# The v product with the activations held in TensorE and the v rows streamed, and the sample tokens' v rows gathered

**Trace summary.** One profiled execution on the slowest core, in us unless ns is written; L12 is line 12 of the kernel. 1 busy time (PEld: TensorE's weight loads), 2 busy tenths in 40 slices (PEclk: granted clock), 3 DMA queues, 4 the chain that ended last, 5 costly groups with the idle time before them and its releaser, 6 DMA issues.

```text
span 2292.1 us, 39123 instructions
## 1 busy us (share of the span) xinstructions
PE 2217.9 (97%) x16867; PEld 2098.8 (92%) x16867; DVE 1460.4 (64%) x1980; ACT 848.1 (37%) x765; POOL 18.6 (1%) x60
## 2 busy tenths in 40 slices
PE   5799999999999999999999999999999999999997
PEld 0377788799999999999999999999999999999996
DVE  3336675643788877899994334466566666665668
ACT  0222442332334344554544333333333333333333
POOL 0000000000000000000000000000000000000000
PEclk8899999999999999999999999999999999999998
DMA  9987668766355554665666556656566555555542
GB/s 399 393 325 308 267 255 329 300 231 257 129 180 198 189 186 169 220 236 213 211 217 223 187 210 218 237 212 207 206 224 225 208 205 206 204 206 206 206 163 81
DMA packets 112139, 518.42 MB, mean 226 GB/s; under 512 B 8464, under 2 KB 45712, under 8 KB 54672
## 3 DMA queue, kind: packets, MB, share of 16 engines
q1 hardware_dynamic: 65904, 432.71, 51.4%
q10 hardware_dynamic: 45968, 82.17, 9.9%
q0 software_dynamic: 144, 1.73, 0.2%
HBM read 474.28 MB, written 41.99 MB: 225 GB/s over the span
## 4 chain that ended last, share of the span: by engine, by line
PE 90%; DMA 5%; DVE 3%; ACTq 1%; ACT 1%; issue 0%; SPq 0%; DVEq 0%
PE ps L1491 15%; PE ps L1492 15%; PE ps L1497 15%; PE ps L1757 11%; PE ps L1765 11%; PE ps L1758 11%; DMA raw<-in_w_stream_dram 3%; PE ps L1531 3%; PE ps L1728 2%; PE ps L1571 2%; DMA x<-in_w_stream_dram 2%; PE ps L1572 2%; PE ps L1578 2%; DVE w_lo L616 1%; ACTq L1388 1%; PE ps L1704 0%
## 5 line engine op out<-in xcount | busy, mean ns | idle before, releaser
L1491 PE MATMUL ps<-act_hi,w_hi 128*128 128x288 f32 x2624 | 713.3, 299 | 1.6 <-ACT w_hi L1185 1.6
L1492 PE MATMUL ps<-act_lo,w_hi 128*128 128x288 f32 x2624 | 706.7, 296 | 0.0
L616 DVE TENSOR_TENSOR w_lo<-raw,w_hi 128x2048 fp32r<-128x2048 f32 x196 | 448.6, 2289 | 304.2 <-ACT w_hi L1185 299.1
L1757 PE MATMUL ps<-gw_hi,w_hi 128*128 128x288 f32 x2048 | 546.9, 295 | 2.1 <-ACT w_hi L1185 2.1
L1758 PE MATMUL ps<-gw_lo,w_hi 128*128 128x288 f32 x2048 | 546.3, 295 | 0.0
L1491 PEld LDWEIGHTS ps<-act_hi,w_hi 128*128 128x128 f32 x2624 | 494.0, 188 | 22.1 <-issue 21.7
L1185 ACT ACTIVATE w_hi<-raw 128x2048 fp32r<-128x2048 f32 x212 | 405.9, 1915 | 258.6 <-DMA raw<-in_w_stream_dram 121.1
L1492 PEld LDWEIGHTS ps<-act_lo,w_hi 128*128 128x128 f32 x2624 | 493.7, 188 | 0.3
L1757 PEld LDWEIGHTS ps<-gw_hi,w_hi 128*128 128x128 f32 x2048 | 385.9, 188 | 2.3 <-ACT w_hi L1185 2.3
L1758 PEld LDWEIGHTS ps<-gw_lo,w_hi 128*128 128x128 f32 x2048 | 385.2, 188 | 0.0
L1497 PE MATMUL ps<-act_hi,w_lo 128*128 128x288 f32 x2624 | 373.9, 295 | 0.0
(11 more groups left out here) (195 smaller groups left out, 1367.1 us busy)
## 6 DMA issues: line engine op xcount, KB each, us to landing
raw<-in_w_stream_dram SPq DMA_DIRECT2D x372, 1024.0 KB, 4.9
x<-in_w_stream_dram SPq DMA_DIRECT2D x32, 1024.0 KB, 7.8
gelus<-acc ACTq DMA_DIRECT2D x16, 1152.0 KB, 5.7
gates_dense<-mix ACTq DMA_DIRECT2D x18, 1024.0 KB, 7.9
gates_in<-gates_dense ACTq DMA_DIRECT2D x16, 1152.0 KB, 8.2
act_hi<-gelus ACTq DMA_DIRECT2D x15, 1152.0 KB, 11.8
mix<-in_w_stream_dram SPq DMA_DIRECT2D x4, 1024.0 KB, 9.0
x<-in_x_dram ACTq DMA_DIRECT2D x1, 2304.0 KB, 15.3
```

Source lines behind the costliest of these rows:

```text
L616: V.tensor_tensor(w_lo[:, s, :], raw_of(u), w_hi[:, s, :].bitcast(F), ALU.subtract).then_inc(lo_ready, 1)
L1491: mm(bank(b, T), w_hi[:, s, w], act_hi[:, c, :], start=c == 0, stop=False)
L1492: n = mm(bank(b, T), w_hi[:, s, w], act_lo[:, c, :], start=False, stop=False)
L1757: mm(bank(2 + b, T), w_hi[:, s, w], gw_hi[:, par, e, :], start=e == 0, stop=False)
```

**Starting point.**

| what | value |
| --- | --- |
| time, median of 3 runs | 2298.72 us |
| lowest and highest run | 2295.55 and 2301.34 us |
| span of the profiled execution | 2292.1 us |
| TensorE matmul, busy | 2217.9 us (97%), 16867 instructions |
| VectorE, busy | 1460.4 us (64%) |
| ScalarE, busy | 848.1 us (37%) |
| GpSimd, busy | 18.6 us (1%) |
| read from and written to HBM | 474.28 MB and 41.99 MB |
| share of TensorE in the chain that ended last | 90% |

**Computes.**

```python
def peer(h, wq, keys, eu, ev):
    ...
    eidx = jnp.take_along_axis(cidx, sel, axis=-1)
    gates = jax.nn.softmax(top, axis=-1)
    ...
    def block(args):
        xb, ib, wb = args
        act = jax.nn.gelu(jnp.einsum('td,ted->te', xb, eu[ib]))
        return jnp.einsum('te,ted->td', wb * act, ev[ib])
```

**Change tried.** In the v stage the gate products (`gw_hi`, `gw_lo`, 128 experts by 128 tokens) become the stationary operand, and 512 columns of v stream past them. Tokens lie on the output's partitions, two blocks of 128, so the stage handles the 256 prompt tokens alone. A unit of v now holds two blocks of 256 columns of four expert groups (half of the group's eight), so two units make one set of 512 output columns. The result is turned back by 32 transposes in the last group. For the 32 sample tokens, GpSimd gathers the chosen v rows: the 4096 pairs of token and expert are laid out as 32 slots of 128 partitions, each slot is fetched by eight indirect DMAs (1 KB per partition each), and VectorE multiplies each slot by its gate times gelu and sums into `v_sum`; sixteen small products with `fold` then add up the partitions of a token. The dense gates are made for the prompt tokens only, and a group's gelus are stored in two parts. The loops of the v stage are written out instead of looping on the chip.

```diff
-NCH = T // TCH
+NCH = TD // TCH
 BT = 8
-NBT = T // BT
+NBT = TD // BT
 ROUTE_US = 3.7
 GATE0_AT = 116
...
+TILES0 = ((), (0,), (1, 2), (3, 4), (5, 6), (7,), (), ())
+SLOTS = NB * NS
+PICK_AT = [12 + 3 * s for s in range(SLOTS)]
+FOLD_AT = P - 2 * EG
...
+                elif u >= V0:
+                    g, j, h = v_slot(u)
+                    r = row(v_unit(g) + 2 * j)
+                    sp.dma_start(raw[:, slot(u), :].rearrange("p (a n) -> p a n", a=2),
+                                 w_stream[r:r + 2, :, 1024 * h:1024 * h + 1024].rearrange("a p n -> p a n")
+                                 ).then_inc(raw_in[slot(u)], 16)
...
+            def pick_rows(s):
+
+                at_least(pool, rows_used, s - 1)
+                for d in range(EG):
+                    pool.indirect_dma_start(out=picked[s % 2][:, 2 * P * d:2 * P * (d + 1)], out_offset=None, in_=v_blocks,
+                                            in_offset=bass.IndirectOffsetOnAxis(ap=at_row[:, s:s + 1], axis=0),
+                                            element_offset=d * P * EG * 2 * P).then_inc(rows_in[s % 2], 16)
+
+            pool.wait_ge(pick_ready, 1)
+            pool.wait_ge(gw_ready, EG)
+            pick_rows(0)
+            pick_rows(1)
+            for b in range(2):
+                pool.wait_ge(gelu_out[b], 32 * (NG // 2))
+            for s in range(SLOTS):
+                pool.indirect_dma_start(out=act_s[:, s:s + 1], out_offset=None, in_=samp_at,
+                                        in_offset=bass.IndirectOffsetOnAxis(ap=at_gelu[:, s:s + 1], axis=0)
+                                        ).then_inc(act_in, 16)
+            for s in range(2, SLOTS):
+                pick_rows(s)
...
-            def v_group(lo_of, tile, par, turn, unit, units, uses, last=None):
-
-                start = isinstance(uses, int) and uses == 0
-                if not start:
-                    for b in range(4):
-                        dve.wait_ge(vbank_free[b], uses)
-                for k in range(EG):
-                    lo_of(k)
-                    for j in TILES[k] if last is None else ():
-                        gated(tile + j, 2 - par, j, par, turn)
-                    dve.wait_ge(vhalf_done, units + (k + 1))
-                    for h in range(2):
-                        c = 2 * k + h
-                        if h == 1:
-                            dve.wait_ge(pe_unit, unit + (k + 1))
-                        if start:
-                            if c == 0:
-                                for b in range(2):
-                                    dve.wait_ge(gelu_out[b], 16 * (NG // 2))
-                            n = V.tensor_copy(acc[:, c, :], bank(2 + c % 4, T))
-                        else:
-                            n = V.tensor_tensor(acc[:, c, :], acc[:, c, :], bank(2 + c % 4, T), ALU.add)
-                        n.then_inc(vbank_free[c % 4], 1)
-                        if last:
-                            last(c)
-                    for j in TILES[k] if last is None else ():
-                        gated_low(tile + j, j, par)
...
+            def weigh_rows(s):
+
+                if s == 0:
+                    dve.wait_ge(act_in, 16 * SLOTS)
+                    link(V.tensor_tensor(act_s, act_s, gate_s, ALU.mult))
+                at_least(dve, rows_used, s)
+                dve.wait_ge(rows_in[s % 2], 16 * EG * (s // 2 + 1))
+                if s == 0:
+                    n = V.tensor_scalar(v_sum, picked[0], act_s[:, 0:1], None, ALU.mult)
+                else:
+                    n = V.scalar_tensor_tensor(out=v_sum, in0=picked[s % 2], scalar=act_s[:, s:s + 1], in1=v_sum,
+                                               op0=ALU.mult, op1=ALU.add)
+                n.then_inc(rows_used, 1)
+
+            def add_pair(g, j):
+
+                for t in range(2):
+                    b = 2 * (j % 2) + t
+                    at_least(dve, vbank_free[b], g * 2 + j // 2 if g < NG - 1 else (NG - 1) * 2)
+                    if t == 0:
+                        dve.wait_ge(vhalf_done, g * 4 + j + 1)
+                    else:
+                        dve.wait_ge(pe_unit, v_unit(g) + 2 * j + 2)
+                    a = acc[:, t, 512 * j:512 * (j + 1)]
+                    if g == 0:
+                        n = V.tensor_copy(a, bank(2 + b))
+                    else:
+                        n = V.tensor_tensor(a, a, bank(2 + b), ALU.add)
+                    n.then_inc(vbank_free[b] if g < NG - 1 else acc_ready, 1)
...
+            def sample_residual():
+
+                dve.wait_ge(fold_mm, 1)
+                out = bank(7).rearrange("p (c b t) -> p c b t", b=NB, t=NS)
+                tmp = v_sum[:, 0:512].rearrange("p (c b t) -> p c b t", b=NB, t=NS)
+                link(V.tensor_tensor(tmp, out, mod[:, 5, :, 1:].unsqueeze(3).to_broadcast([P, DC, NB, NS]), ALU.mult))
+                link(V.tensor_tensor(x[:, :, SEQ:T], x[:, :, SEQ:T], v_sum[:, 0:512].rearrange("p (c t) -> p c t", t=NB * NS), ALU.add))
...
+            for n in range(P):
+                (g, j, h), k = v_slot(V0 + n), n % EG
+                if n < P - 1:
+                    lo(V0 + n + 1)
+                tiles = (TILES0 if g == 0 else TILES)[k] if g < NG - 1 else ()
+                for i in tiles:
+                    gated(g + 1, i)
+                if n in PICK_AT:
+                    weigh_rows(PICK_AT.index(n))
+                if n == FOLD_AT + 2:
+                    sample_residual()
+                if n == P - EG:
+                    link(V.memset(rstd[:, 0, :], 0.0))
+                if g == NG - 1 and j:
+                    for c in (4 * j - 4 + 2 * h, 4 * j - 3 + 2 * h):
+                        finish(c)
+                if n == 1:
+                    for b in range(2):
+                        dve.wait_ge(gelu_out[b], 32 * (NG // 2))
+                if h == 1:
+                    add_pair(g, j)
+                for i in tiles:
+                    gated_low(g + 1, i)
+            for c in range(DC - 4, DC):
+                finish(c)
             inv_std(5, rstd[:, 0, :])
             for q in range(NQ):
                 n = DC // NQ
                 c = slice(q * n, (q + 1) * n)
...
-            def second_product(unit, tiles, par, uses):
-
-                pe.wait_ge(gw_ready, tiles + EG)
-                for k in range(EG):
-                    s = k % SPL
-                    pe.wait_ge(hi_ready, unit + (k + 1 + NSPLIT - M0))
-                    for h in range(2):
-                        b = (2 * k + h) % 4
-                        at_least(pe, vbank_free[b], uses + (2 * k + h) // 4)
-                        for e in range(EG):
-                            w = slice(e * 2 * P + h * P, e * 2 * P + (h + 1) * P)
-                            mm(bank(2 + b, T), w_hi[:, s, w], gw_hi[:, par, e, :], start=e == 0, stop=False)
-                            n = mm(bank(2 + b, T), w_hi[:, s, w], gw_lo[:, par, e, :], start=False, stop=False)
-                    n.then_inc(pe_hi, 1)
-                    pe.wait_ge(lo_ready, unit + (k + 1 + NSPLIT - M0))
-                    for h in range(2):
-                        b = (2 * k + h) % 4
-                        for e in range(EG):
-                            w = slice(e * 2 * P + h * P, e * 2 * P + (h + 1) * P)
-                            n = mm(bank(2 + b, T), w_lo[:, s, w], gw_hi[:, par, e, :], start=False, stop=e == EG - 1)
-                        n.then_inc(vhalf_done if h == 0 else pe_unit, 1)
...
+            def fold_samples():
+
+                pe.wait_ge(rows_used, SLOTS)
+                for c in range(DC):
+                    n = mm(bank(7, NB * NS, c * NB * NS), v_sum[:, c * P:(c + 1) * P], fold[:, :], start=True, stop=True)
+                n.then_inc(fold_mm, 1)
+
+            def turn_pair(j):
+
+                pe.wait_ge(acc_ready, 2 * j + 2)
+                at_least(pe, xnew_ready, 4 * (j - 1))
+                for k in range(4):
+                    c = 4 * j + k
+                    for t in range(2):
+                        n = nc.tensor.transpose(bank(j % 2 * 6 + k // 2, P, k % 2 * SEQ + t * P), acc[:, t, c * P:(c + 1) * P], ident[:, :])
+                n.then_inc(turned, 1)
+
+            def second_product(u):
+
+                (g, j, h), s, par = v_slot(u), place(u) % SPL, (u - V0) // EG % 2
+                out = [bank(2 + 2 * (j % 2) + t).rearrange("p (a n) -> p a n", a=2) for t in range(2)]
+                whi, wlo = (w[:, s, :].rearrange("p (a e n) -> p e a n", a=2, e=4) for w in (w_hi, w_lo))
+                pe.wait_ge(hi_ready, place(u) + 1)
+                if j == 0 and h == 0:
+                    pe.wait_ge(gw_ready, (g + 1) * EG)
+                if h == 0:
+                    for t in range(2):
+                        if g < NG - 1 or j < 2:
+                            at_least(pe, vbank_free[2 * (j % 2) + t], g * 2 + j // 2)
+                        else:
+                            pe.wait_ge(acc_ready, 2 * (j - 2) + t + 1)
```

(192 more changed lines are left out.)

75 lines of the change are left out of this document (31 added, 44 removed).

**Effect.** The edit saved 3.5% of the run time.

| what | before | after |
| --- | --- | --- |
| time, median | 2299.61 us (4 runs, 2295.55 to 2301.34) | 2216.07 us (4 runs, 2214.57 to 2217.63) |
| span of the profiled execution | 2292.1 us | 2212.8 us |
| TensorE matmul, busy | 2217.9 us, 16867 instructions | 2125.0 us, 13760 instructions |
| GpSimd, busy | 18.6 us | 441.7 us |

The ratio on record is 0.9645, with a 95% interval of 0.9631 to 0.9658: the change makes the kernel faster by 3.5%. The two medians of the table are 83.5 us apart.

A forecast was written before the change was run, and what follows sets the result against it. The prediction took TensorE, busy with matmul issue throughout the v stage, as the bound. It summed 2299 - 127 (v stage) - 6 (dense gates) + 12 (additions and longer end) = 2178 us, and predicted 2180 us, range 2155 to 2230.

The forecast's parts named there:

- its sign: Whole kernel: faster, chance 0.92; same 0.02; slower 0.06.
- two sources: v stage: 127 us less, from fewer columns for the prompt tokens and 12 ns per matmul paid half as often.
- the fixed cost of a matmul: v stage: about 12 ns per matmul beside the columns, so 225 ns for 512 columns and 691 us in all.
- The additions on TensorE: TensorE: sixteen products that fold the samples and 32 transposes add some 7 us.
- The longer end: End of the v stage: the last chunks must be turned before the residual, some 5 us more.
- The 6 us from the dense gates: Dense gates: two of 18 chunks of tokens go, 96 small matmuls, about 6 us less.
- VectorE and DMA fit in the shorter unit: v stage, unit of 5.4 us: VectorE needs 4.6 us, tight; DMA share is 0.9 in all.
- A DMA share of 0.9: v stage: 0.60 becomes 0.70 at the faster pace, and the gathers add 0.20, with bursts.
- The feared way to slower: v stage: GpSimd gathers at 2.8 us each make a slot 22 us, the kernel 2330 us; slower has chance 0.06.
- bursts of DMA: v stage: bursts at DMA share 0.9; little added for them, but the range's upper side put there.

**Why the prediction was right in its sign, and 36 us too low.**

**The cause of the gain.** The prediction named two sources: fewer columns, and a fixed cost paid for half as many matmuls. Only the first is worth much. TensorE streams columns almost without a break through the v stage, and the change streams fewer: 6144 x 288 = 1.77 million before, 3072 x 512 = 1.57 million after, exactly the 32 sample tokens of 288 less. With that alone (the old form, with the sample tokens' columns and so their sums left out), the time fell from 2297.24 to 2210.89 us, 86 us; the whole change brought it from 2299.61 to 2216.07 us, 84 us. Holding the activations instead of the weights, with half as many matmuls, is worth little: the changed kernel with every matmul cut in two had a v stage 9.8 us longer, and what the new form adds spends that again. The old form with 256 columns was as fast as the whole change (ratios 0.9621 and 0.9645, with overlapping intervals).

**The step that failed: the fixed cost of a matmul.** The prediction took 288 columns as 120 ns at 2.4 GHz and the other 12 ns as paid once per matmul, so that 512 columns would take 225 ns and the stage's matmuls 691 us. Measured at granted clock 1.00 were 117.4 ns (old form) and 118.1 ns (matmuls cut in two) for 256 columns, 132.4 for 288 and 232.3 for 512. The line through the last two costs 0.446 ns for a column, where 2.4 GHz gives 0.417, and 4 ns for a matmul. So most of the 12 ns grow with the columns; why a column costs more than 0.417 ns is not shown. The matmuls take 3072 x 232.3 = 714 us, and this term of the sum was 23 us too low. The error was to split one measured row into two terms by assumption; scaling with the columns alone gives 818 x 256/288 = 727 us for the stage and 2209 us for the kernel, before what the change adds.

**The stop at the start, not foreseen: 9.9 us.** TensorE waited 9.5 us at its third unit and then ran some 5 us at half clock. ScalarE rounds the weights, and it also issues the loads of gates and gelus. The gates of group 1 go into `act_lo` now, which the u product reads to its end, so their load joins three others, and ScalarE issues four in a row, 16 us of its queue, ahead of a rounding that TensorE needs; and VectorE waits in order for the gelus. (The kernel before issued three loads there, and TensorE waited 2.1 us.) With the loads of group 2 issued at the fifth unit the longest wait was 4.2 us and the stage 730.9 us. With ScalarE's wait for the stored gelus and VectorE's gating later as well, it was 0.6 us and the stage 726.7 us, against 736.6. With the gathers and all other work for the samples left out, the stop stayed, 8.4 us.

**The additions on TensorE: 7 us predicted, and 12.7 us beside the matmuls.** In the kernel with the stop removed, the stage is 12.7 us above its 714 us of matmuls. The products that fold the samples and the 32 transposes show 8.0 us busy there, about as predicted; TensorE waited 2.0 us for `acc` and 0.6 us for weights, and 2.1 us aren't named. The sum had no place for such time: it took 818 - 691 = 127 us as saved, but the old stage's matmuls come to 6144 x 132.4 = 813 us, so 5 us beside them were counted as saved too. The longer end grew by 3.4 us where 5 were expected. The 6 us from the dense gates did not show in the time: TensorE made 96 products fewer there and was busy 48.9 us instead of 54.5, but it waited 2.9 us for VectorE at them, which it did not before, and all that lies ahead of the v stage was only 1.0 us shorter. Between executions of the runs here that end moved over 5 us, so what this term is worth stays open.

**What held.** VectorE and DMA fit in the shorter unit: VectorE at 78% and DMA at 0.87 to 0.90, with TensorE busy for whole windows. A DMA share of 0.9 was the forecast, from 0.70 for the streams (0.71 to 0.74 without the gathers) and 0.20 for the gathers. That last term hit by luck in part: it reckoned 32,768 packets of 1 KB at 47 ns as 102 us of all sixteen engines, which is 96 us, and the trace has 11,872 packets of 2.7 KB and 85 us for 240 of the 256 gathers. The feared way to slower, GpSimd too slow with the gathers, didn't come about: one took 1.49 us and 0.3 us of issue, not 2.8, so that a slot (128 rows, fetched by eight gathers) needs 14.3 us of the 16.7 at hand. That is near: by an estimate from these figures, at 1.8 us for one GpSimd would set the pace. Taking the whole sample path away shortened the stage by only 4.7 us.

As a sum, against a forecast stage of 691 + 7 = 698 us: 23 for the matmuls, 9.9 for the stop and 5.7 for the rest beside the matmuls are the 38.6 us that the measured 736.6 us are above it. The range, 2155 to 2230 us, held the 2216 us, but its upper side was there for bursts of DMA, and those cost little, since the stage without the whole sample path was only 4.7 us shorter; that the range covered a mis-sized matmul and a stop at the start of the stage was luck.

**What to carry to other kernels.**

Where TensorE streams without a break, count columns first: what removes columns pays in full, and what only makes matmuls longer paid 3 ns for each one saved here. Don't split one measured duration into a clock term and a fixed term; take two lengths from the trace, or scale with the columns and carry the other split as a rival. When a buffer gets a second use, look for the loads that must now wait for its last reader: they come all at once, in an in-order queue, ahead of work that another engine needs. Where GpSimd issues gathers beside a busy VectorE, price them from a trace with both at work: here they took 0.94 us or up to 3.4 by what VectorE did. A gather can take over a dense product for a few tokens, if the time to issue it, slot by slot, stays below the pace of the stream.

**What the runs showed of the hardware.**

- At granted clock 1.00 a float32r matmul costs 0.446 ns for a column and some 4 ns beside, from 288 and 512 columns (132.4 and 232.3 ns); for 256 that gives 118.1 ns, and 117.4 and 118.1 were measured. At the lower level matmuls of 512 columns started 0.43 us apart, just 512 / 1.2 GHz. The Trainium skill, page "TensorE: Matmul & The Clock Gate", section "Wait — 56ns, not 53.3ns?", gives N / 1.2 GHz cold and N / 2.4 GHz plus about 2.5 ns warm. The cold part agrees; the warm one is 215.7 ns there for 512 columns, and this trace has 232.3, so here the measurement decides. The section names no element type, so whether float32r makes the difference is not shown.
- The gathers, 32 MB, 1 KB for each partition and DMA, took the DMA share from 0.71 to 0.74 (without them) up to 0.87 to 0.90 without slowing TensorE by anything that the windows show.
- An indirect DMA of 128 rows of 1 KB held GpSimd 0.94 us at the least and 1.49 us in the mean of the stage, and the long ones go with VectorE's work. Of the 285 indirect DMAs that the trace has from 1440 us on (32 of them fetch the samples' gelus), 92 began while VectorE made a low part (2.29 us, two inputs of 128 x 2048 from SBUF): 88 of them took longer than 1.05 us, and 84 of these ended 0.81 to 0.83 us after the low part did. The 8 that began in a weighing of rows ended 0.81 or 0.82 us after it. The other 185 took at most 1.23 us, those behind a 512-column sum from PSUM 0.96 at most. So what a gather costs depends on what VectorE is doing when it starts: eight at 0.95 us and 0.3 us of issue would be 10.0 us for a slot (an estimate) where 14.3 were spent. No run varied this by itself. The timeline shows one short and one long (start, duration; GpSimd is POOL, VectorE is DVE):

```profile
1698.12 0.94 POOL L646 DMA_INDIRECT rows<-in_w_stream_dram,csil  x1 [0.30 <-issue]
1699.14 2.29 DVE L677 TENSOR_TENSOR w_lo<-raw,w_hi 128x2048 fp32r<-128x2048 f32 x1 [1.35 <-ACT w_hi L1297]
1699.37 2.89 POOL L646 DMA_INDIRECT rows<-in_w_stream_dram,csil  x1 [0.30 <-issue]
```

- ScalarE's queue needed up to 8.51 us to issue one load of 1 MB when three others stood ahead of it; in the kernel before, the last of three loads there took 8.96 us. Four in a row aren't needed for that: further on in the stage two are issued for each group, and in the kernel with the stop removed the second of them took 3.27 to 8.89 us from 1480 us on, without making TensorE wait more than 0.6 us. Why it is held is not shown by these runs; that the work behind it waits is.
